# A pooling mix that takes its norm factor and its shift at the outlet, and a first attention whose reduction starts from the negated sink

## The edit

**Pooling mix.** With f the norm's factor of a token, a the scale of a column and s its shift, before computed (h f a + s) W. Now PE multiplies (h a) W, and f and s W come in at the outlet. The factor can be applied there because z has tokens on its partitions, so f is one number per partition. In detail:

- ACT cuts h a into its upper part behind each square of layer 0's down products (8 ACTIVATE 128x256), DVE the lower part one tile later (`lower_scaled`, 8 instructions 128x256). `spread("mix1")`, `apply` and `upper` of this norm go, and its six fillers.
- PE multiplies s, as a column repeated 128 times, with the pool weights (`shift_through`, twice 12 matmuls 128x256, one half ahead of the norm's sums, one behind), ACT copies the two results out (`shift_out`, 128x512) into `sw`, which is the old tile `junk`. Two small instructions cut s itself into parts.
- DVE makes z8 from PSUM as z f + sw (8 instructions 128x256), where ACT copied. DVE's two cuts of the next weights stand behind them, the second behind the third residual; ACT's two cuts stand around the second `shift_out`.
- For the norm behind the pooling mix (ffn1) POOL adds squares up to 4 only; PE takes 5 and 6 as single columns too.

**First attention.** The reduction runs on the negative, with a minimum that starts from the negated sink, so that its result is the exponential's bias. L2149 and DVE's wait on its own result go; each exponential waits for its own reduction, and has scale -1. POOL writes the negated sink.

```diff
+ADDED = {"ffn1": 4}
@@ mean_square_rest
-                P.wait_ge(*pool.at("sum", norm, KT - 2))
-                for t in range(2):
-                    te.matmul(ps[:, t:t + 1], sq[:, 0, t * 128:(t + 1) * 128], ones[:, 0:1], start=t == 0, stop=False, skip_group_check=True)
-                idle(2 * (norm != "mlp2"))
+                added = ADDED.get(norm, KT - 2)
+                P.wait_ge(*pool.at("sum", norm, added))
+                for k in (0, *range(added + 1, KT - 1)):
+                    if k:
+                        P.wait_ge(*act.at("sq", norm, k))
+                    for t in range(2):
+                        te.matmul(ps[:, t:t + 1], sq[:, k, t * 128:(t + 1) * 128], ones[:, 0:1], start=(k, t) == (0, 0), stop=False, skip_group_check=True)
+                idle(2 * (norm not in ("mix1", "mlp2")))
@@ tensor_program, behind swiglu(0, "ffn0", "mix1")
-                if layer == 0:
-                    spread(after)
+            def shift_through(i, u):
+                _, hi, lo = unit_of(u)
+                P.wait_ge(*lo_done(u))
+                P.wait_ge(*dve.at("shl"))
+                ps = take(RO, ("sw", i), (act, ("sw", i)))
+                for e in range(2):
+                    g = 2 * i + e
+                    for c in range(2):
+                        o = e * 512 + c * T
+                        x, y = columns(shh[:, 2 * g + c:2 * g + c + 1]), columns(shl[:, 2 * g + c:2 * g + c + 1])
+                        end = mm3(ps[:, e * T:(e + 1) * T], x, y, hi[:, o:o + T], lo[:, o:o + T], c == 0, c == 1)
+                end.then_inc(*pe.up(("sw", i)))
...
+            shift_through(0, pair[0])
+            mean_square_rest("mix1")
+            shift_through(1, pair[1])
@@ scalar_program, exponentials0
-                A.wait_ge(*dve.at("nmax", i))
+                    A.wait_ge(*dve.at("nmax", i, u))
-                    sc.activation(pr, pr, ACT.Exp, bias=st[:, 16 + n:17 + n], accum_out=st[:, 32 + n:33 + n]).then_inc(*act.up(("exp", i, u)))
+                    sc.activation(pr, pr, ACT.Exp, bias=st[:, 16 + n:17 + n], scale=-1.0, accum_out=st[:, 32 + n:33 + n]).then_inc(*act.up(("exp", i, u)))
@@ scalar_program, swiglu behind each square of layer 0
+                        sc.activation(xh[:, j, :], h[:, j, :], ACT.Copy, scale=scl[:, 3, j:j + 1]).then_inc(*act.up(("xh", "mix1", j)))
@@ scalar_program, pooling mix
-            upper("mix1", mods[:, 1, 0:8], xh, ("x", "ffn0"))
...
+            shift_out(0)
             deviation("mix1")
+            split([early.pop(0)])
+            shift_out(1)
+            split([early.pop(0)])
@@ vector_program, head0
-                    ve.tensor_tensor_reduce(..., scale=1.0, scalar=-3e38, op0=ALU.add, op1=ALU.max, accum_out=st[:, n:n + 1])
-                V.wait_ge(*dve.now())
-                ve.scalar_tensor_tensor(st[:, 16 + 2 * i:18 + 2 * i], st[:, 2 * i:2 * i + 2], -1.0, nsink[:, j:8:4], ALU.mult, ALU.min)
+                    ve.tensor_tensor_reduce(..., scale=-1.0, scalar=nsink[:, j + 4 * u:j + 4 * u + 1], op0=ALU.add, op1=ALU.min, accum_out=st[:, 16 + n:17 + n])
@@ vector_program, pooling mix
-            apply("mix1", h, scl[:, 3, :], mods[:, 1, 0:8], xh, xl)
...
+                    ve.scalar_tensor_tensor(z8[:, 2 * g + t, :], ps_of(("z", g, t))[:, 0:T], dev[:, NORMS.index("mix1"), t:t + 1], sw[:, g, :],
+                                            ALU.mult, ALU.add).then_inc(*dve.up(("z", g, t)))
```

More of the change, by code:

```diff
@@ L764, in scores0 @@
                 j, t = PAIRS0[i]
-                two = [take(RA if i < 4 else RAS, ("s", i, u), (dve, ("smax", i, u))) for u in range(2)]
+                two = [take(RA if i < 4 else RAS, ("s", i, u), (dve, ("nmax", i, u))) for u in range(2)]
                 P.wait_ge(*dve.at("q", j))
@@ L952, in tensor_program @@
                         end = mm3(ps[:, 0:T], xh[:, 2 * g + c, q], xl[:, 2 * g + c, q], hi[:, o:o + T], lo[:, o:o + T], c == 0, c == 1)
-                    end.then_inc(*pe.up(("z", g, t), ("unit", u)) if g % 2 and t else pe.up(("z", g, t)))
-                if g % 2:
-                    F.done(u)
+                    end.then_inc(*pe.up(("z", g, t), ("unit", pair[g // 2])) if g % 2 and t else pe.up(("z", g, t)))
             pe.note(("x", "mix1"))
@@ L1636, in swiglu @@
                 store(NH0 - 1)
+                if layer == 0:
+                    A.wait_ge(*dve.at("ada", 1, 7))
+                    sc.activation(shh[:, :], mods[:, 1, 0:8], ACT.Copy).then_inc(*act.up("shh"))
                 n = 0
@@ L1650, in scalar_program, with shift_out @@
             swiglu(0, "ffn0", "mix1", "layer0", ahead)
-            deviation("mix1")
-            upper("mix1", mods[:, 1, 0:8], xh, ("x", "ffn0"))
[L1653 to L1662, removed]
+            weights("poolw", 1)
+            weights("poolw", 1)
+            early = F.early(3)
+            def shift_out(i):
+                A.wait_ge(*pe.at("sw", i))
+                sc.activation(flat(sw[:, 2 * i:2 * i + 2, :]), ps_of(("sw", i))[:, :], ACT.Copy).then_inc(*act.up(("sw", i)))
+            shift_out(0)
+            deviation("mix1")
+            split([early.pop(0)])
+            shift_out(1)
+            split([early.pop(0)])
             c = F.raw("poolm")
@@ L2236, in swiglu @@
                 m3 = dve.now()
+                if layer == 0:
+                    V.wait_ge(*dve.at("ada", 1, 15))
+                    scaled(3, C("nm", 8, 16), mods[:, 1, 8:16])
+                    dve.note("scl3")
+                    V.wait_ge(*act.at("shh"))
+                    ve.tensor_tensor(shl[:, :], mods[:, 1, 0:8], shh[:, :].bitcast(F32), ALU.subtract).then_inc(*dve.up("shl"))
                 n = 0
@@ L2246, in swiglu @@
                     residual(after, j, ("down", layer), mods[:, layer, 40 + j:41 + j])
+                    if layer == 0 and j > 0:
+                        lower_scaled(j - 1)
+                if layer == 0:
+                    lower_scaled(KT - 1)
             V.wait_ge(*dve.at("ada", 0, 39))
@@ L2250, in vector_program @@
             swiglu(0, "ffn0", "mix1", 2, ahead)
[L2252 to L2253 removed]
+            inverse_deviation("mix1")
             ve.tensor_tensor(gcol[:, :], mods[:, 1, 16:24], C("ps"), ALU.mult).then_inc(*dve.up("gcol"))
             scaled(4, C("nf", 8, 16), mods[:, 1, 32:40])
[L2256 to L2259 removed]
+            weights("poolw", 1)
+            weights("poolw", 1)
             early = F.early(3)
[L2261 removed]
+            V.wait_ge(*dve.at("rs", "mix1"))
+            for g in range(4):
+                V.wait_ge(*act.at("sw", g // 2))
+                for t in range(2):
+                    V.wait_ge(*pe.at("z", g, t))
+                    ve.scalar_tensor_tensor(z8[:, 2 * g + t, :], ps_of(("z", g, t))[:, 0:T], dev[:, NORMS.index("mix1"), t:t + 1], sw[:, g, :],
+                                            ALU.mult, ALU.add).then_inc(*dve.up(("z", g, t)))
+            split([early.pop(0)])
             c = F.raw("poolm")
@@ L2762, in sums @@
             def sums(norm):
-                for k in range(1, KT - 1):
+                for k in range(1, ADDED.get(norm, KT - 2) + 1):
                     G.wait_ge(*act.at("sq", norm, k))
```

50 lines of the change are left out of this document (27 added, 23 removed).

## The computation

```python
xn = modulate(rms_norm(h, norm_mix_g[layer]), sh1, sc1)     # rms_norm * (1 + sc1) + sh1
y = pool_mix(xn, pool_w[j], pool_scale[j])   # layer 1: per group of 256 columns, window mean minus self, then @ w_pool
h = h + g1 * y
hn = modulate(rms_norm(h, norm_ffn_g[layer]), sh2, sc2)
h = h + g2 * swiglu(hn, ffn_w1[layer], ffn_w3[layer], ffn_w2[layer])

logits = jnp.concatenate([s_win, s_ctx, sink_logits(sink, s_win.shape[:-1])], axis=-1)   # layer 0
p = jax.nn.softmax(logits, axis=-1)
```

## The kernel as it stood

| | |
|---|---|
| median of 3 runs | 1151.94 us (1147.38 to 1156.61) |
| profiled execution: its time, its span | 1155.73 us, 1153.6 us |
| PE busy over the span | 1118.0 us (97%) |
| DVE, ACT, POOL busy | 812.4, 588.4, 135.3 us |
| mean granted clock of TensorE | 0.986 |
| first attention | 80 to 127 us of the span |
| layer 0's down products | 276 to 335.8 us |
| from there to layer 1's feed-forward | 335.8 to 365.4 us |

### Profiler output for the unedited kernel

One profiled execution on the slowest core, in us unless ns is written; L12 is line 12 of the kernel. 1 busy time (PEld: TensorE's weight loads), 2 busy tenths in 40 slices (PEclk: granted clock), 3 DMA queues, 4 the chain that ended last, 5 costly groups with the idle time before them and its releaser, 6 DMA issues.

```text
span 1153.6 us, 23772 instructions
## 1 busy us (share of the span) xinstructions
PE 1118.0 (97%) x10093; PEld 1056.2 (92%) x10093; DVE 812.4 (70%) x1443; ACT 588.4 (51%) x1086; POOL 135.3 (12%) x145
## 2 busy tenths in 40 slices
PE   8898999999989999999999999999999999999998
PEld 2786889999988999999989888889989999999998
DVE  6887889898885766645765787879545667777553
ACT  2646654545445545554465777753324556556342
POOL 0002100000101000011100264624400002000000
PEclk9899999999998999999988999999999999999999
DMA  9965189888882577540733332332024554855610
GB/s 388 396 242 183 57 353 360 327 332 339 329 313 80 212 271 276 185 168 25 294 147 110 111 115 106 111 110 74 4 74 163 187 199 179 330 186 183 217 63 14
DMA packets 32220, 225.34 MB, mean 195 GB/s; under 512 B 3569, under 2 KB 4721, under 8 KB 5105
## 3 DMA queue, kind: packets, MB, share of 16 engines
q1 hardware_dynamic: 30530, 221.21, 51.4%
q10 hardware_dynamic: 1584, 2.62, 0.7%
HBM read 222.76 MB, written 1.05 MB: 194 GB/s over the span
## 4 chain that ended last, share of the span: by engine, by line
PE 87%; DVE 7%; ACT 4%; DMA 1%; issue 1%; POOL 0%; DVEq 0%; POOLq 0%
PE bank L574 23%; PE bank L575 23%; PE bank L576 23%; DVE sb_wlo L2012 2%; PE bank L593 1%; DMA sb_ring<-in_ada 1%; PE bank L1091 1%; PE bank L1122 1%; ACT sb_whi L1437 1%; PE bank L602 1%; PE bank L1100 1%; PE bank L1287 1%; PE bank L1305 1%; PE bank L1301 1%; PE bank L665 1%
## 5 line engine op out<-in xcount | busy, mean ns | idle before, releaser
L574 PE MATMUL bank<-sb_xh,sb_whi 128*128 128x256 f32 x1480 | 418.7, 283 | 2.5 <-DVE sb_wlo L2012 2.2
L575 PE MATMUL bank<-sb_xl,sb_whi 128*128 128x256 f32 x1480 | 411.1, 278 | 0.0
L576 PE MATMUL bank<-sb_xh,sb_wlo 128*128 128x256 f32 x1480 | 411.1, 278 | 0.0
L2012 DVE TENSOR_TENSOR sb_wlo<-sb_ring,sb_whi 128x1024 fp32r<-128x1024 f32 (+1 forms) x185 | 229.8, 1247 | 112.3 <-ACT sb_whi L1437 111.9
L574 PEld LDWEIGHTS bank<-sb_xh,sb_whi 128*128 128x128 f32 x1480 | 279.5, 189 | 9.5 <-issue 5.6
L575 PEld LDWEIGHTS bank<-sb_xl,sb_whi 128*128 128x128 f32 x1480 | 279.6, 189 | 0.1
L576 PEld LDWEIGHTS bank<-sb_xh,sb_wlo 128*128 128x128 f32 x1480 | 279.3, 189 | 0.0
L1437 ACT ACTIVATE sb_whi<-sb_ring 128x1024 fp32r<-128x1024 f32 (+1 forms) x185 | 194.4, 1054 | 100.3 <-PE bank L576 84.7
L2012 DVE TENSOR_TENSOR sb_wlo<-sb_more,sb_whi 128x1024 fp32r<-128x1024 f32 x110 | 133.5, 1222 | 64.1 <-ACT sb_whi L1437 64.1
L574 PE MATMUL bank<-sb_hh,sb_whi 128*128 128x256 f32 x608 | 168.4, 277 | 0.0
L575 PE MATMUL bank<-sb_hl,sb_whi 128*128 128x256 f32 x608 | 167.8, 276 | 0.0
(11 more groups left out here) (401 smaller groups left out, 1852.1 us busy)
## 6 DMA issues: line engine op xcount, KB each, us to landing
sb_more<-in_w SPq DMA_DIRECT2D x34, 1024.0 KB, 6.0
sb_ring<-in_w SPq DMA_DIRECT2D x32, 1024.0 KB, 5.7
sb_ring<-in_adaT SPq DMA_DIRECT2D x24, 1024.0 KB, 7.0
sb_ring<-in_f SPq DMA_DIRECT2D x22, 1024.0 KB, 4.9
sb_more<-in_adaT SPq DMA_DIRECT2D x20, 1024.0 KB, 8.3
sb_ring<-in_gn SPq DMA_DIRECT2D x8, 1024.0 KB, 4.9
sb_ring<-in_gd SPq DMA_DIRECT2D x8, 1024.0 KB, 4.9
sb_ring<-in_up SPq DMA_DIRECT2D x8, 1024.0 KB, 7.8
```

What stands on the lines that cost most here:

```text
L574: te.matmul(out, wh, rh, start=start, stop=False, skip_group_check=skip)
L575: te.matmul(out, wh, rl, start=False, stop=False, skip_group_check=skip)
L576: return te.matmul(out, wl, rh, start=False, stop=stop, skip_group_check=skip)
L2012: ve.tensor_tensor(lo, x, hi.bitcast(F32), ALU.subtract).then_inc(*lo_dve.up(n))
```

## Expected

PE, busy for 97% of the span, was taken to bound the kernel. 8.0 us from the pooling mix and 1.4 from the first attention make 9.4 off 1151.94, so 1142.5 us, range 1137 to 1148.

## Timing with the edit

Run time went down by 0.72%.

| | before | changed |
|---|---|---|
| median | 1154.69 us (7 runs, 1147.38 to 1157.28) | 1143.68 us (7 runs, 1140.64 to 1146.60) |
| profiled execution: its time, its span | 1155.73, 1153.6 us | 1141.37, 1139.6 us |
| ratio | 1 | 0.9928 (95% interval 0.9900 to 0.9955) |

By the ratio the change takes 8.3 us (5.2 to 11.5), within 1% of no change. A second set of 6 runs, beside other runs of before (median 1152.12), gave 1146.43 us and 0.9947 (0.9926 to 0.9968).

A forecast was written before the change was run, and what follows sets the result against it.

The forecast's parts named there:

- PE's list sets the stretch: Pooling mix up to layer 1's feed-forward: PE's new list, run without waits, takes 21.64 us against 29.63, 8.0 less.
- upper bound of 2.8 us: Shift products: a repeated column as stationary side may cost twice the ordinary matmul, 2.8 us more for all 24.
- lower bound: Shift products: the ordinary matmul's price, 1.40 us per half of 12, since nothing in the trace is faster at this shape.
- POOL "when PE's window matmuls end as well", margin "nil": Pooling mix: POOL's four sums at 0.85 us end near 352.0 with PE's window matmuls, so PE doesn't wait; no margin.
- The eight cuts in the down products, taken as nothing: Layer 0's down products: eight cuts add 3.8 us on DVE and 8 x 0.42 on ACT, hidden by PE, cost nothing.
- The attention, 1.4: First attention: exponentials start about 0.8 us earlier, PE's waits shrink and an instruction goes; 1.4 us less.
- bounds of 0.4 and 2.7: First attention's gain: 0.4 us if only the last wait goes, 2.7 if all three go (1.06, 1.30, 0.36).
- The falls in the sum: Pooling mix and norm chain at full clock: last pair to feed-forward 3.40 us; with a clock fall 1.16 more.
- POOL's wait with the fall behind it: Rival, pooling mix: POOL's sums end 1 us late and the norm chain costs 1.16 more; gain 7.2, 1144.7 us; chance 0.14.
- The attention gives nothing: Rival, first attention: ACT's next waits for PE take up the start gained; gain 8.0, 1143.9 us; chance 0.12.
- The slow rival: Rival, new stretch: clock stays at 1.2 GHz, 8.7 us more there, less 1.4 elsewhere; 1159.2 us; chance 0.04.
- the rival "more": Rival: attention gives 2.7 and the clock fall ahead of layer 0's feed-forward goes, 1.2; gain 11.9, 1140.0 us; chance 0.08.

The follow-up runs named there:

- experiment 5: The changed kernel with PE's norm sums of the pooling mix ahead of both shift halves, as before had them; ratio to before 0.9953 (0.9935 to 0.9971).
- experiment 1: The kernel before with only the new reduction, exponential and sink of the first attention; ratio to before 0.9999 (0.9978 to 1.0020), at equal clock -1.6 us.
- experiment 9: The kernel before, unchanged, run once more for a second profile; stretch from the first norm pair to layer 1's feed-forward 28.60 us.
- Experiments 3: The changed kernel with POOL adding all six squares for the norm behind the pooling mix, as before; ratio to before 0.9936 (0.9911 to 0.9961).
- 6: The changed kernel with POOL's six sums and four filling matmuls ahead of PE's wait for them; ratio to before 0.9926 (0.9905 to 0.9948).
- 10: The changed kernel with POOL's six sums, run once more; PE waited 1.86 us, last pair to feed-forward 4.19 us.
- 11: The changed kernel with POOL's six sums and four fillers ahead of that wait, run once more; last pair to feed-forward 3.41 us.

## Review

### Why the prediction was right, and where it was not

**The time: inside the range, in part by luck.** The forecast of 1142.5 was counted from 1151.94, the median of three runs of before; from the median of all seven, 1154.69, the same 9.4 us would give 1145.3. The gain measured at equal clock, 7.4 and 6.8, is some 2 us less than forecast, and the reasons below are about as large: falls of the clock that aren't in every run, and 0.95 us in the stretch, less 0.5 that the attention gave on top.

**PE's list sets the stretch: right.** The shift halves and the products z came within 0.12 us of their terms. The repeated column costs what an ordinary matmul does: the first shift half starts one every 0.116 us (twelve from 332.84 to 334.23), the second one every 0.120, so nothing of the upper bound of 2.8 us came. The reason for the lower bound, that nothing in the trace is faster at this shape, was a misreading: before's own down products start every 0.113 us (nine from 334.75 to 335.77); for 24 matmuls that would be 0.1 us. The first shift half hides the last residual and its square, as laid out; experiment 5 takes it away and pays 0.9.

**POOL "when PE's window matmuls end as well", margin "nil": the step that was mis-sized.** The second cut was put at 1.23 us and took 1.75, since POOL's first sum had begun just ahead of it (345.33 and 345.40), and POOL's second sum then took 1.52 for 0.73. The Trainium skill (SBUF — State Buffer, section SBUF: two separate sides) says that DVE, in an instruction with two operands in SBUF, and GpSimd share one pair of ports, which whoever starts first holds for its whole instruction. The trace agrees: 0.53 us more for the cut, 0.79 for the sum, and neither with the cut late. So the fourth residual began at 347.07, where the prediction had counted 0.4 to 0.5 us of slack for PE, the window matmuls waited 0.45 and the sums ended late. That made 0.7 of the 0.95 us by which the stretch is longer than the sum. The other 0.24 is what stays with the cut late: 0.2 more in each of the two rows with single columns, 0.17 less in the window matmuls. The trace of before showed it beside the down products, in rows that the prediction didn't use (DVE, then POOL):

```profile
331.70 1.75 DVE L2056 CUSTOM_DVE_ANT_0 sb_more<-sb_more,sb_cB,sb_col 128x1024 f32<-128x1024 f32 x1
...
331.11 1.26 POOL L2768 TENSOR_TENSOR sb_sq<-sb_sq 128x256 f32<-128x256 f32 x1 [7.47 <-ACT sb_sq L1459]
```

**The eight cuts in the down products, taken as nothing: right.** PE is busy for 56.80 of 56.80 us. In the 59.80 us ahead of the stretch DVE is now busy for 52.47 (50.71 before, some 54 said).

**The attention, 1.4: right in place, slightly small.** Timelines of DVE, ACT and PE after:

```profile
78.35 0.75 DVE L2173 CUSTOM_DVE_ANT_0 sb_SBs<-bank,sb_con,sb_nsink 128x512 f32<-128x512 f32 x1 [0.19 <-PE bank L780]
79.21 0.73 ACT L1557 ACTIVATE sb_SBs<-sb_SBs,sb_st 128x513 f32<-128x513 f32 x1 [1.69 <-DVE sb_st L2173]
116.58 1.33 PE L804 MATMUL bank<-sb_con,sb_SBs 128*128 128x128 f32 x8 [1.33 <-DVE sb_st L2173]
```

The exponential starts 0.86 us behind the reduction (0.7 to 0.8 said, 1.54 before). Of the three waits of the earlier trace rows, 1.06 went wholly where 0.8 was taken, 1.30 stayed (1.33), 0.36 went. The whole, 1.6 to 1.9 by experiment 1, lies between the bounds of 0.4 and 2.7.

**The falls in the sum: right in the profile, not in the times.** Of the 8.0 us, some 2 were falls of the clock that the new list doesn't have: 1.16 on the chain, and one in the products z. There fifteen matmuls start every 0.214 us (347.58 to 350.79) in place of 0.117, 1.8 times and not the twice that the prediction took for half clock, which is 1.5 us. PE's timeline of experiment 9, before without that fall, shows that part of it was hidden:

```profile
343.43 0.39 PE L574 MATMUL bank<-sb_whi,sb_xh 128*128 128x256 f32 x1 [2.16 <-ACT sb_z L1660]
...
356.11 0.61 PE L610 MATMUL bank<-sb_con,sb_sq 128*128 128x1 f32 x4 [1.42 <-POOL sb_sq L2768]
```

Between these rows lie 12.68 us; with the fall it is 13.37 (346.06 to 359.43) and, in experiment 1, 13.82. At full clock PE runs into DVE's cuts and waits longer for POOL, so the fall was worth 0.7 to 1.1. All profiles of the new stretch in the changed kernel and with the mix alone are free of falls. Without them the forecast was 7.1 to 7.5, and at equal clock 7.4 and 6.8 came. But the step from one profiled execution to the median assumed that the falls of that execution are those of every run. In a second profile of before only one of the two came, and from 540 to 640 us the clock falls for 7 to 24 us in one execution or another, which moves the whole time by more than these 2 us. The mean clock of all runs hardly rose (0.9903 before, 0.9911 and 0.9900 after). Whether these 2 us are in the times can't be told.

**The rivals.** POOL's wait with the fall behind it was half right: a remnant of the wait stayed (0.5 on the weight load) and no fall came. Experiments 3, 6, 10 and 11 bear the mechanism out, with two profiles each: with the wait both fell, with the same wait filled neither. By the Trainium skill (TensorE: Matmul & The Clock Gate, section A second HAM failure mode: psum-queue depth-cycling) short idles are enough; here the waits of 0.35 us that each chain has left the clock alone in most profiles, and ten of the eleven falls in the table above came behind waits from 1.1 us on. "The attention gives nothing" is refuted by experiment 1, at equal clock and by its trace. The slow rival didn't come in any profile. The fall ahead of layer 0's feed-forward went as the rival "more" had it, but not by a shorter wait, which stayed at 1.32 in this profile (0.68 in the kernel's second one): the old attention had the fall in 3 of 4 profiles, the new one in none of 5 with the same wait. Why is open.

### What to carry over

Write the bottleneck engine's new list down and price it row by row; then ask of each instruction that is moved beside another engine's what that engine does just then, since a cut of 1.23 us was 1.75 there. Fill a wait of the tensor engine, or take it away, where a chain of single results follows: the clock then stayed up in eight of nine profiles. And before a gain of less than 1% is read from times, compare the mean granted clock of the runs, or count inside the profiles from a mark ahead of the change: the attention's 1.6 to 1.9 us were invisible without it.

### What was not expected of the hardware

- Nearly all of the scatter between runs of one kernel is the clock: 0.85 us for each 0.001 of mean granted clock, with 0.8 us left.
- The reduction that starts from a value per partition takes 0.75 us for 128x512, where the one with a constant took 0.69. It also takes the minimum of the negated scores, so which of these costs the 0.06 is open.
- A fall can come without a wait just ahead (experiment 5), and the same wait of 1.3 us can leave the clock alone in one kernel and not in another.
- The same matmuls of 128x256 run at two paces with the granted clock at 1.00: ahead of layer 0's feed-forward they start every 0.113 us in the changed kernel's first profile (35 steps from 140.31 to 144.28) and every 0.118 in its second (38 steps from 140.31 to 144.78). With the new attention each pace has five of the ten profiles, with the old one all four have 0.113. It sets whether PE's wait for POOL behind them is 1.3 or 0.7 us; why is open.
